# Two transformer blocks on one core: another order of the compression and linear-attention steps, and other PSUM banks

**Trace summary.** One profiled execution on the slowest core, in us unless ns is written; L12 is line 12 of the kernel. 1 busy time (PEld: TensorE's weight loads), 2 busy tenths in 40 slices (PEclk: granted clock), 3 DMA queues, 4 the chain that ended last, 5 costly groups with the idle time before them and its releaser, 6 DMA issues.

```text
span 855.5 us, 13090 instructions
## 1 busy us (share of the span) xinstructions
PE 824.0 (96%) x5359; PEld 733.5 (86%) x5359; DVE 598.4 (70%) x945; ACT 454.3 (53%) x798; POOL 95.3 (11%) x106
## 2 busy tenths in 40 slices
PE   6998999799999999998999999999998999999997
PEld 5876888689999988887998689999886999999885
DVE  5876766777666755548668757675768689999644
ACT  5755546446555534445476544753478554455433
POOL 4100000000000000000400000000000355555100
PEclk9999999999999999999999999999999999999999
DMA  8753544454755555453866333424643455655551
GB/s 311 230 170 131 187 146 147 148 158 162 240 169 183 197 196 182 163 199 104 255 189 197 98 100 99 149 99 148 222 148 99 145 169 179 197 181 168 195 195 49
DMA packets 85387, 143.47 MB, mean 168 GB/s; under 512 B 5026, under 2 KB 43200, under 8 KB 85328
## 3 DMA queue, kind: packets, MB, share of 16 engines
q1 hardware_dynamic: 83008, 137.11, 49.1%
q0 software_dynamic: 2160, 5.46, 2.2%
q10 hardware_dynamic: 160, 0.07, 0.0%
HBM read 141.05 MB, written 1.05 MB: 166 GB/s over the span
## 4 chain that ended last, share of the span: by engine, by line
PE 83%; DVE 10%; ACT 5%; issue 1%; DMA 1%; SPq 0%; DVEq 0%; ACTq 0%
PE PS L1210 80%; DVE low_r L2235 3%; PE PS L1219 2%; ACT high L1751 1%; DVE AR_f L2243 1%; DMA low_f<-in_w_in_dram 1%; ACT WK_f L1748 1%; DVE AR_f L2235 1%; DVE X L2235 1%; ACT HTh L1751 1%; ACT AR_f L1745 0%; DVE HTl_r L2235 0%; DVE WK_f L2243 0%; ACT AR_f L1748 0%; DVE WK_f L2239 0%
## 5 line engine op out<-in xcount | busy, mean ns | idle before, releaser
L2235 DVE TENSOR_TENSOR low_r<-low_f,high 128x1024 fp32r<-128x1024 f32 x254 | 324.7, 1322 | 90.4 <-ACT high L1751 90.4
L1751 ACT ACTIVATE high<-low_f 128x1024 fp32r<-128x1024 f32 (+1 forms) x262 | 256.6, 1030 | 78.8 <-DMA low_f<-in_w_down_dram 34.5
L1210 PE MATMUL PS<-HTh,high 128*128 128x256 f32 x888 | 254.1, 286 | 2.1 <-DVE HTl_r L2235 1.1
L1210 PE MATMUL PS<-HTl_r,high 128*128 128x256 f32 x888 | 251.6, 283 | 0.0
L1210 PE MATMUL PS<-HTh,low_r 128*128 128x256 f32 x856 | 242.4, 283 | 0.0
L1210 PE MATMUL PS<-high,AR_r 128*128 128x512 f32 (+1 forms) x656 | 193.1, 376 | 0.4 <-DVE AR_f L2243 0.4
L1210 PEld LDWEIGHTS PS<-HTh,high 128*128 128x128 f32 x888 | 170.0, 191 | 4.0 <-issue 2.5
L1210 PEld LDWEIGHTS PS<-HTl_r,high 128*128 128x128 f32 x888 | 170.1, 192 | 0.1
L1210 PEld LDWEIGHTS PS<-HTh,low_r 128*128 128x128 f32 x856 | 163.9, 192 | 0.0
L1210 PEld LDWEIGHTS PS<-high,AR_r 128*128 128x128 f32 (+1 forms) x656 | 116.6, 180 | 24.2 <-DVE AR_f L2243 0.6
L1210 PE MATMUL PS<-low_r,AR_r 128*128 128x512 f32 (+1 forms) x328 | 121.1, 373 | 0.0
(11 more groups left out here) (182 smaller groups left out, 851.9 us busy)
## 6 DMA issues: line engine op xcount, KB each, us to landing
low_f<-in_w_in_dram SPq DMA_DIRECT2D x40, 1024.0 KB, 5.2
low_f<-in_w_up_dram SPq DMA_DIRECT2D x38, 1024.0 KB, 5.1
low_f<-in_w_down_dram SPq DMA_DIRECT2D x27, 1024.0 KB, 4.9
low_f<-in_w_out_dram SPq DMA_DIRECT2D x8, 1024.0 KB, 5.1
low_f<-in_w_xkv_dram SPq DMA_DIRECT2D x4, 1024.0 KB, 5.5
low_f<-in_w_branch_gla_dram SPq DMA_DIRECT2D x2, 1024.0 KB, 5.2
low_f<-in_w_branch_nsa_dram SPq DMA_DIRECT2D x2, 1024.0 KB, 5.0
low_f<-in_w_xq_dram SPq DMA_DIRECT2D x2, 1024.0 KB, 5.2
```

The costliest lines, as they stand in the source:

```text
L1210: return nc.tensor.matmul(o, l, r, start=start, stop=stop, skip_group_check=True)
L1751: return nc.scalar.activation(o, i, ACT.Copy, bias=0.0, scale=1.0)
L2235: return nc.vector.tensor_tensor(o, a, b, op)
```

**Timings so far.**

- median of 3 runs: 857.29 us
- lowest, highest: 857.28, 859.74 us
- profiled execution, its own time: 857.29 us
- its span: 855.5 us
- mean granted TensorE clock: 0.994
- TensorE matmul busy: 824.0 us, 96%
- VectorE busy: 598.4 us, 70%
- ScalarE busy: 454.3 us, 53%
- GpSimd busy: 95.3 us, 11%

**Computes.**

```python
def compress_blocks(kv, pos_emb, w1, w2):     # once for keys (c = 0), once for values (c = 1)
    ...
    flat = blocks.transpose(0, 1, 3, 2, 4).reshape(B, n_cmp, H, CMP_BLOCK * dh)
    return jax.nn.gelu(flat @ w1) @ w2

def gla(q, k, v, r, a_low, w_alpha2, b_alpha, norm_g):
    ...
    log_a = jax.nn.log_sigmoid((a_low @ w_alpha2 + b_alpha).astype(f32)) / GLA_TAU
    b = jnp.cumsum(log_a.reshape(shp_k), axis=2)
    b_last = b[:, :, -1:]
    q_d = q * jnp.exp(b)
    k_d = k * jnp.exp(-b)
    k_s = k * jnp.exp(b_last - b)
    att = jnp.where(causal, jnp.einsum('bnihd,bnjhd->bnhij', q_d, k_d), 0.0)
    o_intra = jnp.einsum('bnhij,bnjhe->bnihe', att, v)
    state_inc = jnp.einsum('bnjhd,bnjhe->bnhde', k_s, v)
    decay = jnp.exp(b_last[:, :, 0])
    ...   # scan: state = decay * state + inc;  o_inter = q_d @ state
```

**Change tried.** The second `cmp_z` moves from ahead of the last key/value projections to behind the first GELU. The low split of a weight unit that stood ahead of the first GELU now comes where the filling next asks for it. The two `cmp_m` take banks 0 and 1 in turn, and no longer 4 and 5. One `yield` goes from `keys_and_queries`, so that one unit of filling stands later. `gla_m` leaves the first step of `nsa` and becomes the first step of `gla`, with a `yield` of its own; three waiting `yield`s of `gla` go.

```diff
@@ keys_and_queries
         self.step("gat")
         next(q)
-        for c in range(2):
-            self.step("cmp_z", c=c)
+        self.step("cmp_z", c=0)
         for br in range(2):
             self.small(("kv", br, 2), True)
             self.step("kv", br=br, part=2, u=u)
...
         self.cmp_first(0)
         self.step("gla_e")
-        self.lows()
         self.step("cmp_g", c=0)
+        self.step("cmp_z", c=1)
         yield
         yield
         self.cmp_first(1)
...
             self.step("cmp_t", c=c)
         yield
-        yield
         for c in range(2):
             self.gbank(("co", c))
             self.step("cmp_o", c=c)
@@ cmp_first
         u = self.take("w1")
-        self.use(("cm", c), [4 + c])
+        self.gbank(("cm", c))
         self.step("cmp_m", c=c, u=u)
@@ gla
+        self.step("gla_m")
+        yield
         bank0(("gk",))
         self.step("gla_k")
         yield
-        bank0(("gs", 0))
-        self.step("gla_s", n=0)
-        yield
-        yield from self.gla_scores(0, bank0)
-        for n in range(1, 3):
+        for n in range(3):
             bank0(("gs", n))
             self.step("gla_s", n=n)
             yield
-        yield from self.gla_sums(0, bank0)
+            if n == 0:
+                yield from self.gla_scores(0, bank0)
+            elif n == 2:
+                yield from self.gla_sums(0, bank0)
         self.step("gla_n", i=0)
         yield
-        yield
         yield from self.gla_scores(1, bank0)
-        yield
         yield
         yield from self.gla_sums(1, bank0)
         self.step("gla_n", i=1)
         yield
         self.step("gla_r")
-        yield
         yield
         yield
@@ nsa
             if n < 8:
                 self.step("nsa_e", n=n)
-            if n == 0:
-                self.step("gla_m")
```

**Outcome.** Change in run time: +0.68%.

The changed kernel takes 865.04 us (median of 12 runs, 861.01 to 869.16), the kernel before 859.04 us (12 runs, 857.24 to 860.70): ratio 1.0068, 95% interval 1.0048 to 1.0089. It is slower by about 6 us. The twelve times of the changed kernel are spread over 8 us. With the profiled execution, which took 865.17 us, and 27 later ones there are 40, from 860.9 to 869.2 us without a gap, and their median is 864.06 us. The time follows the mean clock that was granted to TensorE in the same execution: the twelve at 0.996 took 860.9 to 863.2 us, the eight at 0.985 to 0.987 took 867.1 to 869.2 us.

What follows compares the result with a forecast made beforehand. TensorE was taken to bound the stretch from 440 to 605 us, with only waits able to move. The terms +1.4 + 1.3 - 0.6 - 0.8 - 0.7 gave +0.6 us: 857.9 us, range 855.2 to 860.3.

Steps and rivals of the forecast that it cites:

- gains of 2.1 us: Three terms of the sum: 0.6 us for the first turned weights' wait, 0.8 for the third state matmul's, 0.7 for the clock.
- +1.4 us up to the second compression product: Second compression waits for VectorE's later weight split, starts near 450.6 us instead of 447.9: +1.4 us, bank wait included.
- +1.3 us ahead of the output matmul: One filling unit fewer before the compression's output matmul; VectorE's copies come about 461 us, wanted at 459.5: +1.3 us.
- 1.9 us bank wait: First compression matmuls wait some 1.9 us for bank 0 until VectorE has read the decay's gate at 441.1 us.
- The later decay products: Products of `gla_m` leave VectorE's queue ahead of the first attention weights; TensorE's 0.63 us wait goes: -0.6 us.
- The third state matmul: Gets 2 us more TensorE work behind the second state matmul; its 1.09 us wait probably goes: -0.8 us.
- The clock: Granted clock of 0.72 after the third state matmul's wait, worth 1.4 us, may stay full, an even chance: -0.7 us.
- best case: VectorE's queue keeps up, the new 2.7 us of waits stay away, old waits and clock loss go: 853.5 us.

**Why the prediction was wrong.**

The prediction was 857.9 us, no measurable change, in a range up to 860.3 us: 0.6 us over the 857.29 us that the kernel before had then. The changed kernel took 865.0 us, 6.0 us over the 859.0 us that the kernel before took in the same series.

The change has two halves, which were also run apart: the compression half (the second compression product behind the first GELU, banks 0 and 1, one unit of filling fewer) and the linear attention half (the decay products later, three waiting slots fewer).

- **The main cause, missed.** The linear attention steps that use bank 1 were moved by a slot. Bank 1 is shared: the scores and the sums of the linear attention use it, and so does each head group of the sparse attention, for turning its compressed weights and for its output. After the change the first scores stand directly ahead of such a turn, and the second chunk pair's sums directly ahead of such an output. TensorE then waits in the middle of its list until another engine has read the bank, 0.75 and 1.48 us in the trace. With only these two uses back in their old slots the kernel went from 1.0068 to 1.0026 of before (861.9 us), about 3.6 us of the 6.0; in the linear attention half alone the same edit took 1.0076 to 0.9999. In the trace the changed kernel waits 4.8 us more than before, 2.2 of them for bank 1 and 2.1 in the compression half, whose cost the prediction had. Against that cost it had set gains of 2.1 us: two shorter waits brought 1.2, and a new one of 1.65 us took them back. The step that failed is the count of waits: the prediction asked what each step needs as input, looked at banks for the compression products alone, and put the banks of the linear attention at nothing without a reason.
- **The size of a bank wait: not in the prediction.** The same collision at the first scores took 0.75 us in the whole change and 3.62 us with the compression left as before, because VectorE then had an evacuation and a 2.35 us weight split in front of its read. So the halves don't add: 3.0 and 6.1 us by themselves, 6.0 together.
- **The compression half: right in mechanism, and near in size.** Forecast: +1.4 us up to the second compression product and +1.3 us ahead of the output matmul, 2.7 in all, with a 1.9 us bank wait that is hidden in the 1.4. The waits in the trace are 1.89 for the bank and 0.55 for the weight split, less the old wait of 1.05 us, which is gone: +1.4. Ahead of the output matmul TensorE waits 0.69, where the forecast had 1.3 (its own moments, 461 and 459.5 us, give 1.5). The half by itself took 3.0 us (ratio 1.0037). With the products in their old banks it was no faster (1.0049), and the split's wait grew to 2.5 us: the bank wait was hidden, as forecast.
- **The later decay products: the wait went, but not for the reason given.** The forecast was that the wait of 0.63 us ahead of the first turned weights goes because the products leave VectorE's queue. It did go in the changed kernel. But with the linear attention half alone, where the products have left as well, it was 0.99 us, with VectorE standing 1.63 us for ScalarE in the products' place. With the compression half alone, where they are still in front, it was gone: the filling is shifted by one unit, and a weight split of 2.35 us no longer stands there. So this term of the sum came out by luck. In the changed kernel TensorE waits 1.65 us ahead of turning the decayed keys instead, since the products now stand behind a score step and a 2.4 us weight split on VectorE, one unit of filling ahead of their use. The forecast had no price for that. It isn't the main cost: with the two uses of bank 1 put back the wait was still there (1.6 us) and the kernel was at 1.0026. But the later products and the other missing slots aren't free either. With the linear attention half alone and bank 1 mended, TensorE idled 1.6 us more than before; the time came out equal (0.9999) because the mean granted clock was 0.994 and before had 0.991.
- **The third state matmul:** forecast to lose its wait of 1.09 us with some likelihood; it kept 0.53.
- **The clock: no gain, and no loss on average.** The forecast was that half of a 1.4 us loss near 495 us comes back, 0.7 us in the sum. In the profiled execution it did come back at that place, and 3.3 us were lost at 526 us, behind the new wait of 1.48 us, and 1.7 us near 670 us, where nothing was changed. Over its 40 executions the changed kernel had a mean granted clock of 0.992, between the 0.993 and 0.991 of the kernel before in two series. So the 0.7 us don't show, and the extra time isn't the clock's: at the same granted clock the changed kernel is 5 to 6 us slower, and its waits come to 7.5 us where those of before were 2.8.

The prediction's best case is off by a little, too: 857.3 us less the three old waits (2.8) and the clock loss (1.4) is 853.1, where it had 853.5. The outcome doesn't depend on it.

Two things stay open. The executions of the changed kernel spread over 8 us with the granted clock, from 861.9 us on average at 0.996 to 868.2 us at 0.985 to 0.987; what makes the clock differ from one execution to the next isn't shown, nor whether the wait of 1.48 us brought on the half clock behind it. With only the second sums moved back, that wait and that loss were gone from the trace, and the mean granted clock of six executions stayed at 0.992. And it isn't shown how the 3.6 us divide between the two places: moving the sums alone gave 1.2 us, with overlapping intervals, and both gave the whole. At the same granted clock the two together were worth 1.8 and 2.8 us, near the 2.2 us of the two waits.

**What to carry to other kernels.**

When interleaved steps share a PSUM bank, moving one of them by a slot is a change to that bank's order as well: list, for every user of the bank, who writes it next and how much stands ahead of the read on the reader's engine. TensorE took its matmuls in the order of its list, so a wait in the middle held up all that stood behind it; keep filling work between the two writers. One unit of 2.8 us and a score step between them were enough here. Two waits that hide one another must be removed together: taking away the bank wait alone moved it, and gained nothing. And where times spread with the granted clock, compare executions at the same clock, and don't take the clock of one traced execution for an effect of the change.

**What the runs showed that was not expected.**

- A wait of 1.5 us on TensorE was followed by 6.6 us at a granted clock of 0.50, a loss of 3.3 us. Waits of 1.89 and 1.65 us in the same trace, at 441 and 476 us, had full clock behind them (1.00 in the windows from 437 to 443 and from 473 to 479 us). So the length of a wait alone didn't tell whether the clock fell.
- One kernel's executions took 860.9 to 869.2 us, and the time went with the mean granted clock, from 0.996 to 0.985.
- Two halves of a change, 3.0 and 6.1 us slower by themselves, were 6.0 us slower together. The compression half shifts the filling units by one, which took the weight split from in front of the read of bank 1.
- ScalarE's two copies of the sums, 0.62 us together, waited behind a 2 us weight split that stood ahead of them in its list, though TensorE, done with the sums at 524.01 us, stood still for them. The Trainium skill's "Perfetto Trace Analysis", section "Tensor Engine Instruction (MATMUL, LD_WEIGHTS)", says so of these engines ("ACT/DVE/GPSIMD are strict FIFO"); the rows at 522.82 and 524.72 us agree.
